# GpSimd's first expert gather waits for the second to last chunk of the weight stream

## The chip, the cores and the metric

The kernel runs on all 8 cores of one Trainium2 chip, with no exchange between them: each core computes 32 of the 256 tokens and reads all the weights itself. The metric is the device time of the slowest core in microseconds. Engines: TensorE (PE), VectorE (DVE), ScalarE (ACT), GpSimd (POOL) and SyncE (SP), which here only starts transfers. The transfers of a core run on its 16 DMA engines.

## The reference

One layer on 256 tokens of width 2048. All matrices are float32.

```python
h = x @ w_in                                   # q, k, v of three attentions and the merge gates
o_a, o_b, o_m = diff_attention(...), nsa_attention(...), memory_attention(...)
y = sum(sigmoid(merge) * (branches @ w_branch)) @ w_out
x = layer_norm(ALPHA * x + y)
# peer_ffn: 8 heads, product keys, 16 of 16384 experts per head and token
q = x @ w_q;  s = q . sub_keys;  two top_k of 16;  top_k of their 256 sums -> experts, gate = softmax
hid = gelu(einsum('cd,chkd->chk', x, u_tab[experts]))
out = einsum('chk,chkd->cd', gate * hid, v_tab[experts])
x = layer_norm(ALPHA * x + out)
```

What matters here is the last part: after the dense weights have been read once, every token picks 128 rows of 8 KB in `u_tab` and 128 rows in `v_tab`.

## The kernel before

**The weight stream.** All dense weights are laid out as 176 chunks of 1 MB (`STREAM`, 128 partitions of 8 KB). SP starts them in order into a ring of 11 buffers (L402). Before chunk n it waits until buffer n - 11 has been multiplied (L398), and until chunk n - 3 has landed (L401), so at most three chunks are in flight. Each buffer has its own landing semaphore `s_ring`. The last 16 chunks are the weights of the expert queries, `("wq0", 0..7)` and `("wq1", 0..7)`: half of the heads each. PE multiplies them at L1101, one chunk being a group of 16 matmuls. The second to last chunk is `("wq1", 6)`, number 174 of the stream from 0, buffer 9.

**The picks.** After `wq0`, DVE finds the first half's experts (`best8`, `picks`) and marks repeated ones (`mark_repeats`, ended by the instruction at L1389, which raises `s_mark`). It goes on with the gates of that half (`gates_of`, whose last and longest instruction is the bf16 product at L1403), with the masks for the coefficient sums (`equal_experts`, L1414), and after `wq1` with the second half's picks.

**The gathers.** POOL starts 64 indirect transfers (`PICKS` = 32 from `u_tab`, then 32 from `v_tab`; L415 to L435): a partition stands for one token and two of the eight heads. Each reads one row of 8 KB for each of 128 partitions, 1 MB. They go into 14 nests: three spare places and the 11 buffers of the stream's ring, which come free as the last chunks are multiplied. A gather waits for the marks of its eight picks (`s_mark`), for its nest (`s_used`, later `s_cut` from PE, `s_dot` from DVE or `s_mixed` from PE), and POOL works strictly in order. The first twelve gathers need only the first half's marks. PE transposes and multiplies the rows of the first half of u (L1065, L1084), DVE takes the dot products of the second half (L1422), and PE mixes the v rows (L1124). Then comes the second layer norm.

Nothing sets an order by costs or due times here: each engine has its list of instructions, and semaphores hold it back.

The order of the two queues on the DMA engines: SP's transfers are on queue q1, POOL's on queue q0.

Of the kernel before, what the change touches and what calls it, by code (L numbers as in the profile page):

```python
# [68 lines left out]
RING = 11  # L69
# [31 lines left out]
SLOT = {x: n for n, x in enumerate(STREAM)}  # L101
# [49 lines left out]
def build(nc, x_t, packed, mem_t, stream, gate_weights, one_row_in, onehot_tab, keys_t, ln_params, band_id, u_tab, v_tab, out):  # L151
    ctx = ExitStack()
    with ctx:
        def sem(name):
            return ctx.enter_context(nc.semaphore(name))
# [11 lines left out]
        def at(off, n, height=P):  # L167
            first, _, tensor = next(x for x in parts if x[0] <= off and off + n <= x[1])
            return tensor[0:height, off - first:off - first + n]
# [149 lines left out]
        s_ring = [sem(f"weights_landed_{s}") for s in range(RING)]  # L319
# [69 lines left out]
        @block.sync  # L389
        def _(sp):  # L390
            for q in range(2):
                part = slice(q * 2048, (q + 1) * 2048)
                sp.dma_start(xt[:, part], x_t[q, :, 0:HW]).then_inc(s_xt[q], 16)
            sp.dma_start(packed_sb, packed).then_inc(s_pack, 16)
            for n in range(SLOTS):
                if n >= RING:

                    sp.wait_ge(s_used, n - RING + 1)  # L398
                if n >= CHUNKS_FLYING:
                    back = n - CHUNKS_FLYING  # L400
                    sp.wait_ge(s_ring[back % RING], 16 * (back // RING + 1))  # L401
                sp.dma_start(ring[n % RING], stream[n, :, 0:HW]).then_inc(s_ring[n % RING], 16)  # L402
            sp.wait_ge(s_norm, 2)
            sp.dma_start(out, final).then_inc(s_out, 16)
            sp.wait_ge(s_out, 16)

        @block.gpsimd
        def _(pool):
            pool.memset(ones, 1.0).then_inc(s_ones, 1)
            pool.memset(eps_sb, LN_EPS)  # L410
            pool.memset(v_cmp, 0.0)
            pool.memset(p_cmp, 0.0).then_inc(s_fill, 1)


            for q in range(2 * PICKS):  # L415
                m = U_ORDER[q] if q < PICKS else V_ORDER[q - PICKS]
                if q < PICKS and m % 8 == 0:
                    pool.wait_ge(s_mark, 1 + m // 8)
                if len(spare) <= q < NEST:
                    pool.wait_ge(s_used, SLOTS - NEST + q + 1)  # L420
                elif q >= NEST:

                    p = BEFORE[q]
                    if p >= PICKS:
                        pool.wait_ge(s_mixed, p - PICKS + 1)
                    elif U_ORDER[p] < TOPK:
                        pool.wait_ge(s_cut, 4 * (U_ORDER[p] + 1))
                    else:
                        pool.wait_ge(s_dot, U_ORDER[p] - TOPK + 1)
                if q == PICKS:  # L430
                    pool.wait_ge(s_hid2c, TURN_GROUP + 1)
                table, pick = (u_tab, pick_u) if q < PICKS else (v_tab, pick_v)
                pool.indirect_dma_start(nest[NEST_OF[q]], None, table, bass.IndirectOffsetOnAxis(  # L433
                    ap=pick[:, m:m + 1], axis=0), bounds_check=EXPERTS - 1,
                    oob_is_err=False).then_inc(s_gath[NEST_OF[q]], 16)  # L435
# [1190 lines left out]
```

## Time and profile before

| | |
|---|---|
| median of 3 runs | 762.38 us (761.97 to 763.19) |
| the profiled execution | 762.93 us |
| its span on the slowest core (7) | 761.1 us |
| spans of the cores | 756.5 to 761.1 us |
| busy share of PE, DVE, ACT, POOL | 81%, 20%, 14%, 12% |
| moved by DMA on core 7 | 253.34 MB, mean 333 GB/s |
| of it q1 (stream) and q0 (gathers) | 187.44 MB and 60.94 MB |

The profiled execution took 1.8 us more than the span of its slowest core, for what lies before the first and after the last instruction. All figures of the trace are of core 7 unless another core is named. "DMA share" is the mean busy share of the 16 DMA engines. A row of the order of time gives the start, the length, the engine, the line, and in brackets how long the engine sat idle before and what ended that; an indirect transfer's length on POOL is the time in which POOL makes it ready, not the time of its data.

### The profile page before, as it was taken

What the parts mean: (1) busy time and instruction counts of PE and PEld (TensorE: products, weight loads), DVE (VectorE), ACT (ScalarE), POOL (GpSimd) and SP (SyncE); (2) the same over time, 40 slices, a digit from 0 to 9 for tenths busy, and PEclk for the clock granted to TensorE, in tenths of its full rate; (3) what the DMA queues carried; (4) which work ended last, traced back from release to release, by engine and by line L of the source; (5) the groups of instructions that cost most, each with busy time, mean ns of one, the idle gap of its engine ahead of it and who ended that gap; (6) DMA issues with size and microseconds to landing.
All of it is one profiled execution on the core that took longest, in us unless ns stands there. A gap on an engine that the chain in (4) does not pass through costs nothing.

```text
span 761.1 us, 8714 instructions; the slowest of 8 cores (756.5 to 761.1 us)
## 1 busy us (share of the span) xinstructions
PE 616.9 (81%) x3723; PEld 253.7 (33%) x3723; DVE 153.6 (20%) x335; ACT 105.5 (14%) x217; POOL 92.0 (12%) x72
## 2 busy tenths in 40 slices
PE   0599989889988999999999667656657899599845
PEld 0134333323333533433544211001224565345200
DVE  0000001000001052200202000001186465863001
ACT  0001201001020020001303101001012455301100
POOL 0000000000000000000000000000033348953310
PEclk9999999999998888888889868555786999989785
DMA  8999999999999999999999999999999999999994
GB/s 266 341 344 332 338 340 340 358 338 346 341 341 337 344 337 335 339 338 346 332 346 341 336 346 332 344 336 337 343 340 339 324 340 335 338 326 347 334 342 156
DMA packets 36821, 253.34 MB, mean 333 GB/s; under 512 B 5110, under 2 KB 5916, under 8 KB 6300
## 3 DMA queue, kind: packets, MB, share of 16 engines
q1 hardware_dynamic: 25920, 187.44, 72.3%
q0 software_dynamic: 9216, 60.94, 23.7%
q10 hardware_dynamic: 1646, 4.40, 1.8%
q8 instruction: 29, 0.48, 0.2%
q14 instruction: 10, 0.08, 0.0%
HBM read 257.90 MB, written 0.26 MB: 339 GB/s over the span
## 4 chain that ended last, share of the span: by engine, by line
DMA 59%; PE 37%; ACT 1%; issue 1%; DVE 1%; SPq 0%; POOL 0%; another core or an unknown queue 0%; POOLq 0%; ACTq 0%
DMA raw_ring<-in_stream 49%; PE ps L701 15%; PE ps L679 5%; PE ps L1065 4%; DMA main<-in_v_tab,work 4%; DMA raw_ring<-in_v_tab,work 4%; PE ps L1050 3%; DMA raw_ring<-in_u_tab,work 3%; PE ps L1084 3%; PE ps L1124 1%; PE ps L837 1%; PE ps L803 1%; PE ps L688 1%; ACT main L448 1%; PE ps L1093 0%
## 5 line engine op out<-in xcount | busy, mean ns | idle before, releaser
L701 PE MATMUL ps<-raw_ring,work 128*128 128x512 f32 x448 | 219.1, 646 | 17.1 <-DMA raw_ring<-in_stream 16.7
L679 PE MATMUL ps<-raw_ring,main 128*32 128x512 f32 x832 | 132.8, 740 | 39.9 <-DMA raw_ring<-in_stream 38.6
L448 ACT ACTIVATE main<-ps 128x512 f32<-128x512 f32 (+7 forms) x152 | 75.4, 521 | 451.9 <-PE ps L701 123.2
L701 PEld LDWEIGHTS ps<-raw_ring,work 128*128 128x128 f32 x448 | 89.5, 205 | 143.7 <-issue 118.7
L433 POOL DMA_INDIRECT main<-in_u_tab,work x9 | 13.8, 1536 | 565.4 <-DVE work L1389 561.1
L679 PEld LDWEIGHTS ps<-raw_ring,main 128*32 128x32 f32 x832 | 21.7, 119 | 126.6 <-DMA raw_ring<-in_stream 82.4
L433 POOL DMA_INDIRECT raw_ring<-in_v_tab,work x26 | 36.9, 1418 | 34.5 <-PE ps L1124 27.8
L1124 PE MATMUL ps<-raw_ring,main 128*32 128x512 f32 x208 | 30.7, 708 | 10.0 <-DMA raw_ring<-in_v_tab,work 8.0
L433 POOL DMA_INDIRECT raw_ring<-in_u_tab,work x23 | 32.6, 1418 | 32.9 <-DVE work L1389 12.6
L1101 PE MATMUL ps<-raw_ring,main 128*32 128x256 f32 x256 | 22.0, 483 | 16.7 <-DMA raw_ring<-in_stream 16.7
L1084 PE MATMUL ps<-main 128*32 128x128 f32 x512 | 27.9, 290 | 7.3 <-ACT main L448 6.9
L1050 PE MATMUL ps<-main 128*96 128x512 bf16 x128 | 29.8, 391 | 0.0
L1422 DVE CUSTOM_DVE_ANT_0 main<-raw_ring,main 128x2048 bf16<-128x2048 f32 x12 | 27.5, 2292 | 10.8 <-DMA raw_ring<-in_u_tab,work 7.6
L1065 PE MATMUL ps<-main,raw_ring 128*128 128x128 f32 x176 | 28.6, 285 | 0.0
L731 PE MATMUL ps<-raw_ring,main 128*32 128x256 f32 x128 | 9.7, 445 | 20.9 <-DMA raw_ring<-in_stream 20.9
L1414 DVE TENSOR_SCALAR main<-main,work 128x2048 bf16<-128x2048 uint16 x32 | 23.7, 764 | 10.6 <-PE ps L1050 5.1
L1065 PEld LDWEIGHTS ps<-main,raw_ring 128*128 128x128 f32 x176 | 19.5, 146 | 6.5 <-issue 6.0
L1327 DVE SCALAR_TENSOR_TENSOR main<-main,ps 128x512 f32<-128x512 f32 x2 | 1.4, 686 | 96.5 <-PE ps L679 48.9
L1050 PEld LDWEIGHTS ps<-main 128*96 128x96 bf16 x128 | 15.9, 127 | 13.9 <-issue 2.8
L1182 DVE COPY main<-ps 128x512 f32<-128x512 f32 x8 | 5.5, 692 | 67.1 <-PE ps L759 67.1
L1101 PEld LDWEIGHTS ps<-raw_ring,main 128*32 128x32 f32 x256 | 8.2, 131 | 29.0 <-DMA raw_ring<-in_stream 21.4
L1124 PEld LDWEIGHTS ps<-raw_ring,main 128*32 128x32 f32 x208 | 5.9, 121 | 35.5 <-DMA raw_ring<-in_v_tab,work 20.9
(223 smaller groups left out, 380.3 us busy)
## 6 DMA issues: line engine op xcount, KB each, us to landing
raw_ring<-in_stream SPq DMA_DIRECT2D x176, 1024.0 KB, 9.2
work<-in_x_t SPq DMA_DIRECT2D x2, 1024.0 KB, 9.5
main<-in_mem_t ACTq DMA_DIRECT2D x1, 2048.0 KB, 21.1
main<-in_keys_t ACTq DMA_DIRECT2D x1, 1024.0 KB
main<-main ACTq DMA_DIRECT2D x24, 32.0 KB, 7.8
main<-in_packed SPq DMA_DIRECT2D x1, 511.0 KB, 18.0
raw_ring<-in_v_tab,work POOLq DMA_INDIRECT x26
main<-in_gates ACTq DMA_DIRECT2D x1, 384.0 KB, 11.9
```

The costliest lines, as they stand in the source:

```text
L433: pool.indirect_dma_start(nest[NEST_OF[q]], None, table, bass.IndirectOffsetOnAxis(ap=pick[:, m:m + 1], axis=0), bounds_check=EXPERTS - 1, ...
L448: return act.activation(dst, src, ACT.Copy, **kw)
L679: last = pe.matmul(ps[ROWS * j:ROWS * (j + 1), bank, :], rows_t, w[:, BAND * j:BAND * (j + 1)], start=first, stop=final)
L701: last = pe.matmul(ps[:, 2 + t, :], x_of[:, 4 * (i % 4) + c, t * P:(t + 1) * P], w[:, c, :], start=i % 4 + c == 0, stop=i % 4 == 3 and c == 3)
L731: last = pe.matmul(ps[ROWS * j:ROWS * (j + 1), 4, 0:M_DH], xq[:, 2 * i + c, :], w[:, c, M_DH * j:M_DH * (j + 1)], start=i + c == 0, stop=i ...
L1050: last = pe.matmul(ps[0:PARTS * ROWS, COEF_BANKS[b], :], gate_at[h][:, k].rearrange("p c r -> p (c r)"), match[m % MATCHES][:, 512 * b:512 ...
L1065: last = pe.transpose(ps[:, 2 + n % 2, P * k:P * (k + 1)], nest[NEST_OF[q]][:, P * c:P * (c + 1)], ident)
L1084: last = pe.matmul(ps[ROWS * k:ROWS * (k + 1), 4, 0:P], rows_of[:, k, i, :], cut[n % 4][:, P * k:P * (k + 1)], start=i == 0, stop=i == 3)
L1101: last = pe.matmul(ps[ROWS * j:ROWS * (j + 1), 1 + h, 0:T], rows_of[:, c % 4, c // 4, :], w[:, k, T * j:T * (j + 1)], start=c == 0, stop=c ...
L1124: last = pe.matmul(ps[ROWS * j:ROWS * (j + 1), MIX_BANK, :], spread[:, m, :], nest[NEST_OF[q]][:, BAND * j:BAND * (j + 1)], start=n == 0, ...
L1414: dve.tensor_scalar(match[m % MATCHES], expert_row[:, 0:SEEN], pick_f[:, h, k:k + 1], None, ALU.is_equal).then_inc(s_match, 1)
L1422: dve.tensor_tensor_reduce(dot_out, nest[NEST_OF[q]], x_rep, 1.0, 0.0, ALU.mult, ALU.add, hidden[:, k:k + 1]).then_inc(s_dot, 1)
```

## The change

POOL's loop gets one more wait ahead of gather 0: the semaphore of the ring's buffer 9 must show its 16th chunk, which is `("wq1", 6)`.

```diff
@@ -416,6 +416,10 @@
                 m = U_ORDER[q] if q < PICKS else V_ORDER[q - PICKS]
                 if q < PICKS and m % 8 == 0:
                     pool.wait_ge(s_mark, 1 + m // 8)
+                if q == 0:
+
+                    n = SLOT["wq1", 6]
+                    pool.wait_ge(s_ring[n % RING], 16 * (n // RING + 1))
                 if len(spare) <= q < NEST:
                     pool.wait_ge(s_used, SLOTS - NEST + q + 1)
                 elif q >= NEST:
```

No instruction moves on any engine. On POOL, before the change, the list from the first gather on reads so (the semaphores waited for in brackets, `repeats_marked` is `s_mark`, `slots_multiplied` is `s_used`):

```order
10 L433 DMA main_51<-in_u_tab,work_50 128x2048 [waits repeats_marked]
11 L433 DMA main_51<-in_u_tab,work_50 128x2048 x2
12 L433 DMA raw_ring_49<-in_u_tab,work_50 128x2048 [waits slots_multiplied] x5
13 L433 DMA raw_ring_49<-in_u_tab,work_50 128x2048 [waits slots_multiplied,repeats_marked]
14 L433 DMA raw_ring_49<-in_u_tab,work_50 128x2048 [waits slots_multiplied] x3
```

And with the change, where the gathers stand at L437 and `weights_landed_9` is the landing of buffer 9:

```order
10 L437 DMA main_51<-in_u_tab,work_50 128x2048 [waits weights_landed_9,repeats_marked]
11 L437 DMA main_51<-in_u_tab,work_50 128x2048 x2
12 L437 DMA raw_ring_49<-in_u_tab,work_50 128x2048 [waits slots_multiplied] x5
13 L437 DMA raw_ring_49<-in_u_tab,work_50 128x2048 [waits slots_multiplied,repeats_marked]
14 L437 DMA raw_ring_49<-in_u_tab,work_50 128x2048 [waits slots_multiplied] x3
```

Only the first gather has a new wait; the eleven behind it in these rows, and all others, stand in the same places and follow it because POOL works in order.

## Rows read from the trace of the kernel before

**Rows 1.** Spans of the cores: span, granted TensorE clock.

```profile
core 1: 760.9 us, clock 0.859
...
core 5: 760.4 us, clock 0.835
core 6: 761.0 us, clock 0.839
core 7: 761.1 us, clock 0.858
```

**Rows 2.** The page: chain that ended last, by engine; DMA in 40 slices.

```profile
DMA 59%; PE 37%; ACT 1%; issue 1%; DVE 1%; SPq 0%; POOL 0%; another core or an unknown queue 0%; POOLq 0%; ACTq 0%
...
DMA  8999999999999999999999999999999999999994
```

**Rows 3.** Stretches: length, busy by engine, clock, DMA share, GB/s.

```profile
562.00:572.00 10.00, 3.14 (x49) 1.18 (x48) 8.87 (x22) 2.19 (x4) 7.90 (x7) 0.97 1.00 346
...
602.00:642.00 40.00, 37.50 (x463) 23.67 (x462) 22.02 (x25) 23.20 (x48) 22.43 (x14) 1.00 1.00 336
...
722.00:740.00 18.00, 9.46 (x56) 1.37 (x56) 0.00 (x0) 0.00 (x0) 2.96 (x3) 0.81 1.00 343
```

**Rows 4.** The chain's last transfer: start, length, what.

```profile
726.34 27.05 DMA raw_ring<-in_v_tab,work
```

**Rows 5.** PE in order of time: the last three chunks multiplied.

```profile
564.82 1.07 PE L1101 MATMUL ps<-raw_ring,main 128*32 128x256 f32 x16 [1.82 <-DMA raw_ring<-in_stream]
567.31 1.07 PE L1101 MATMUL ps<-raw_ring,main 128*32 128x256 f32 x16 [1.42 <-DMA raw_ring<-in_stream]
573.06 1.93 PE L1101 MATMUL ps<-raw_ring,main 128*32 128x256 f32 x16 [4.68 <-DMA raw_ring<-in_stream]
```

**Rows 6.** POOL in order of time: gathers 0, 4, 11, 12 and 18.

```profile
562.48 1.13 POOL L433 DMA_INDIRECT main<-in_u_tab,work  x1 [561.12 <-DVE work L1389]
...
567.66 2.36 POOL L433 DMA_INDIRECT raw_ring<-in_u_tab,work  x1 [0.27 <-issue]
...
578.36 0.99 POOL L433 DMA_INDIRECT raw_ring<-in_u_tab,work  x1 [0.27 <-issue]
591.98 0.99 POOL L433 DMA_INDIRECT raw_ring<-in_u_tab,work  x1 [12.63 <-DVE work L1389]
...
615.23 2.50 POOL L433 DMA_INDIRECT raw_ring<-in_u_tab,work  x1 [11.34 <-DVE work L1422]
```

**Rows 7.** DVE in order of time: two marks, and the gates' last product.

```profile
561.39 0.17 DVE L1389 SCALAR_TENSOR_TENSOR work<-work 128x8 uint32<-128x8 f32 x1
...
567.40 1.76 DVE L1403 TENSOR_TENSOR main<-work,main 128x1536 bf16<-128x1536 bf16 x1
...
591.02 0.17 DVE L1389 SCALAR_TENSOR_TENSOR work<-work 128x8 uint32<-128x8 f32 x1
```

**Rows 8.** DMA queues in 562.48 to 567.1: packets, MB, share of 16 engines.

```profile
q1 hardware_dynamic: 227, 1.66, 100.5%
```

**Rows 9.** The same in 567.1 to 567.3.

```profile
q0 software_dynamic: 3, 0.02, 49.7%
```

**Rows 10.** The same in 567.3 to 576.

```profile
q1 hardware_dynamic: 55, 0.32, 10.7%
```

**Rows 11.** Core 5 in stretches around its gather 18, columns as in rows 3.

```profile
615.00:617.00 2.00, 1.91 (x32) 1.18 (x24) 1.86 (x3) 1.57 (x5) 1.80 (x1) 1.00 0.85 307
617.00:618.50 1.50, 1.50 (x23) 0.93 (x17) 1.50 (x1) 0.98 (x2) 1.23 (x2) 1.00 0.69 257
618.50:619.30 0.80, 0.80 (x13) 0.44 (x12) 0.79 (x2) 0.24 (x1) 0.80 (x1) 1.00 0.66 164
619.30:620.00 0.70, 0.70 (x12) 0.53 (x12) 0.56 (x1) 0.36 (x1) 0.70 (x1) 1.00 0.75 199
620.00:621.00 1.00, 0.99 (x16) 0.59 (x19) 1.00 (x1) 0.82 (x3) 0.73 (x2) 1.00 0.88 328
```

**Rows 12.** Core 5, POOL in order of time: gather 18.

```profile
615.20 2.51 POOL L433 DMA_INDIRECT raw_ring<-in_u_tab,work  x1 [11.34 <-DVE work L1422]
```

## The prediction

> **What bounds the kernel now.** I read the spans of the cores first, then the page's chain and its line of DMA activity, then the stretches after the end of the stream, and last the few microseconds in which the two queues change over. The spans say that three cores are within 0.2 us of the end: 1, 6 and 7 [rows 1]. A delay has to be judged on all of them. The chain is DMA for 59% and PE for 37%, and the DMA line shows full slices to the last but one [rows 2]. In the stretches the share of the 16 DMA engines is 1.00 in 562 to 572, in 602 to 642 and in 722 to 740, at 336 to 346 GB/s [rows 3]. PE meanwhile is busy for 3.1 of 10, 37.5 of 40 and 9.5 of 18 us, and waits for landings at the end. The chain's last transfer takes 27.05 us from POOL's start to its landing [rows 4]: 1 MB takes some 3.1 us at 340 GB/s, so about eight others were ahead of it. From the first gather to the last the kernel is a line of transfers, never dry on core 7. What follows its landing at 726.34 + 27.05 = 753.39 lasts 761.1 - 753.4 = 7.7 us and is not touched. So a microsecond in which the DMA engines have nothing to do moves the end by a microsecond, and nothing that makes PE, DVE or POOL quicker moves it.
>
> **What the change does, step by step.** Only gather 0 gets a wait; eleven gathers that wait for nothing else late stand behind it on POOL, and DVE, PE and SP wait for none of them at this point. SP's queue isn't held.
>
> When is the new wait over? PE takes up the second to last chunk at 567.31, as it lands [rows 5]. POOL starts gather 0 at 562.48, while the mark that released it ended at 561.39 + 0.17 = 561.56: POOL needs 0.92 us from a semaphore to a gather. At gather 12 it is 591.98 - 591.19 = 0.79 [rows 6, 7]. I take 0.85, so gather 0 would start at 568.1 to 568.2, 5.7 us later.
>
> How long does POOL take to make it ready? 1.13 us before. But DVE runs the product at L1403 from 567.40 to 569.16 [rows 7], and the gather that POOL started within it, at 567.66, took 2.36 us where one that meets nothing takes 0.99: it ended 0.87 us after DVE's product did [rows 6]. DVE's work here doesn't depend on gathers, so L1403 stays where it is, and gather 0 now falls into it. Its ready time is then 569.16 + 0.87 = 570.0, not 569.3.
> The Trainium skill has a rule for this, in "DMA: Bandwidth & Descriptors", section "SWDGE vs HWDGE vs iDMA": POOL's descriptor rings are in SBUF, and DVE keeps GpSimd out of it in its 2-port mode. The 2.36 us row agrees.
>
> When does its data begin to flow? Two rows bound it. Under a full stream queue, POOL's row ended at 563.61, q1 alone filled the engines up to 567.1, and the first packets of q0 show in 567.1 to 567.3 [rows 6, 8, 9]: 3.6 us after POOL was done. With a queue that was running dry, on core 5, POOL finished gather 18 at 615.20 + 2.51 = 617.71; the DMA share was 0.66 until 619.3 and was rising after it [rows 11, 12]: 1.6 us. With the change the stream is nearly gone when gather 0 arrives, so the nearer row is core 5's. I take 1.6 and keep 3.6 as the other end. Data from 570.0 + 1.6 = 571.6.
>
> When has the stream run dry? In 567.3 to 576, q1 still took 10.7% of the engines [rows 10], 0.107 x 8.7 = 0.93 us of all sixteen. q0 had carried next to nothing before 567.3, so the same is left with the change, and left alone it is gone by 567.3 + 0.9 = 568.2 (as a mean over engines; the slowest of them ends its share later).
>
> **The sum.** The DMA engines stand idle for 571.6 - 568.2 = 3.4 us that they spent on gathers before. After that the order of transfers is as before, with 3.4 us more: +3.4. The eleven gathers behind come every 1.26 us, and a transfer takes 3.1, so nothing else runs dry: POOL ends gather 11 some 6 to 7 us after 579.4 and then waits for the marks at 591.98 anyhow [rows 6].
> The ends: without the meeting with L1403, 568.1 + 1.13 + 1.6 - 568.2 = 2.6; with it and the long way into the queue, 570.0 + 3.6 - 568.2 = 5.4. Below nothing it can't go by way of the queue, since there are no idle microseconds in rows 3 to win.
>
> What becomes quicker is the last chunk. It landed 5.75 us after the one before it, since gathers shared the engines; the chunk before took 2.49 us [rows 5]. Alone it should land by about 570, some 3 us earlier, and PE's and DVE's second half starts earlier. That is worth nothing on core 7: PE's first transposes would then wait for gather 0 (571.6 + 3.1 and its landing, near 575.5). Where a core does run dry later, it is worth something: core 5's dip around its gather 18 costs it 0.15 x 2 + 0.31 x 1.5 + 0.34 x 0.8 + 0.25 x 0.7 + 0.12 x 1 = 1.3 us of transfer [rows 11], and the release of that gather hangs on DVE's first dot product [rows 12]. A core of this kind would lose some 2 us and not 3.4, but core 5 is not the slowest [rows 1].
>
> Against the profiled execution this gives 762.93 + 3.4 = 766.3. That execution was 0.55 us above the median of the runs, 762.38, and on the median's basis it is 765.8. I forecast 765.8, 0.45% more.
>
> **The rivals.**
> (a) The gap is short and disappears in the noise. It needs data within a microsecond or two of the release, so 569.5 or earlier: 762.38 + 0.9 = 763.3. For it speaks that the slowest DMA engine is still at the last chunk when the others are done, and that what one core leaves idle another may use, if they share a limit; no row here shows whether they do. Against it stand POOL's 0.85 us from semaphore to gather and its 1.13 us, which no row undercuts.
> The Trainium skill gives such a figure ("DMA: Bandwidth & Descriptors", section "Latency and other measured facts": the first byte of a transfer started by GpSimd about 1 us after). By that page, an estimate: 568.1 + 1.0 - 568.2 = 0.9 us, the time of this rival. The trace shows 4.7 us from the start of gather 0 to its first packets [rows 6, 9].
> (b) The change pays. Its place is the second half's chain from the last chunk over DVE's picks and the first dot product to gather 18 at 615.23 [rows 6]: it starts up to 3 us earlier, and if the slowest cores ran dry at that point as core 5 does, their dip would go. That decides only if the gap at the change-over is smaller than the dip. With no gap and a dip of 1.3 us: 761.1. Against it: a share of 1.00 on core 7 in 602 to 642 [rows 3].
> (c) The gap is there and the long way into the queue holds too, or the next masks on DVE delay gathers 1 and 2 as well: 5.4 us, 767.8.
> (d) The wait does nothing, since the chunk had landed anyway. Rows 5 and 6 exclude it: 567.31 is 4.83 us after 562.48.
>
> **How the numbers follow.** The forecast 0.66, (a) 0.19, (b) 0.05, (c) 0.10, (d) nothing. A measurement of this kernel can tell some 0.2%, 1.5 us, from no change. Slower by more than that are the forecast and (c), 0.76. Within it is (a) and about half of (b), whose 1.3 us lies just inside the bound: 0.21. Faster is the rest of (b), 0.03. The range has to reach into (a) at its low end, 763.2, and to 768.0 at its high end, which is (c). The forecast's own range is 2.6 to 4.4 us, 765.0 to 766.8.
>
> **What the profile of the changed kernel would show.** Gather 0 starts 0.8 to 0.9 us after PE takes up the second to last chunk, and takes about 2 us where it meets L1403. The share of the DMA engines falls well below 1 for the first time between the stream and the gathers, with 3 to 4 us missing in 566 to 574, on every core. The last chunk lands about 570. From there the share is back at 1.00 up to 740, and the last landing is later by the same 3.4 us, with 7.7 us behind it. I am wrong if q0 shows packets before 570, if the missing time at the change-over is there and the last landing has not moved (then some slack took it up, and the line of transfers was not the bound), or if the share shows no dip at all.

## The result, and the profile after

The changed kernel takes 766.13 us (median of 17 runs, 764.62 to 774.05), the kernel before on the same chip 763.11 us (17 runs, 761.81 to 773.24). The ratio is 1.0054 [1.0038, 1.0070], so the change costs 0.54%, 4.1 us (2.9 to 5.3). The difference of the two medians is smaller, 3.0 us. The forecast was +3.4 us, 765.8.

The first profile of the changed kernel is of an execution of 774.05 us, with a granted clock of 0.79 on all cores, where the median is 766.13. I therefore read a second execution of the same kernel, called `again` below (768.48 us; the median of its series was 769.21, and of the kernel before in that series 766.39). Its line numbers are 3 higher than in the rows of before: L436 is the gather, L1104 the chunk's multiplication, L1406 the gates' product, L1425 the dot product.

The spans of the cores of `again`, against [rows 1], and from its page the line of DMA activity, against [rows 2]:

```profile
core 1: 765.3 us, clock 0.866
...
core 3: 765.6 us, clock 0.878
...
core 5: 765.0 us, clock 0.835
...
core 7: 766.7 us, clock 0.864
```

```profile
DMA  8999999999999999999999999999979999999994
GB/s 259 342 337 336 337 340 347 357 338 340 337 339 341 342 335 334 342 336 345 335 339 337 334 345 339 333 342 342 340 274 314 340 339 336 325 338 336 339 344 166
```

One slice of the 40 has fallen from 9 to 7. It is the 30th, 556 to 575 us, and it moved 274 GB/s where the slices before it moved 340. The next one moved 314. The other digits of the DMA line read as before.

The same place on core 7 of `again`, PE, POOL and DVE in order of time. They answer to [rows 5, 6, 7]:

```profile
568.84 1.94 PE L1104 MATMUL ps<-raw_ring,main 128*32 128x256 f32 x16 [1.75 <-DMA raw_ring<-in_stream]
...
571.26 1.94 PE L1104 MATMUL ps<-raw_ring,main 128*32 128x256 f32 x16 [0.49 <-DMA raw_ring<-in_stream]
...
569.77 1.22 POOL L436 DMA_INDIRECT main<-in_u_tab,work  x1 [568.41 <-DMA raw_ring<-in_stream]
...
567.40 1.76 DVE L1406 TENSOR_TENSOR main<-work,main 128x1536 bf16<-128x1536 bf16 x1
```

The second to last chunk is taken up at 568.84, and POOL, idle for 568.41 us, is released by that landing and starts at 569.77. The last chunk follows 2.42 us after (571.26), where it took 5.75 before. The stretches of the same core (length, busy time of PE, PEld, DVE, ACT, POOL, granted clock, DMA share, GB/s), against [rows 3]:

```profile
568.00:569.00 1.00, 0.17 (x4) 0.17 (x8) 1.00 (x1) 0.00 (x0) 0.00 (x0) 0.50 0.87 369
569.00:570.00 1.00, 1.00 (x12) 0.43 (x12) 0.97 (x5) 0.00 (x0) 0.23 (x1) 0.50 0.35 147
570.00:571.00 1.00, 0.77 (x8) 0.00 (x0) 0.96 (x3) 0.00 (x0) 0.99 (x1) 0.50 0.06 25
571.00:572.00 1.00, 0.74 (x8) 0.40 (x12) 1.00 (x2) 0.00 (x0) 0.74 (x1) 0.50 0.00 0
572.00:573.00 1.00, 1.00 (x12) 0.20 (x4) 0.18 (x1) 0.00 (x0) 0.73 (x2) 0.50 0.13 16
573.00:574.00 1.00, 0.49 (x6) 0.29 (x2) 0.00 (x0) 0.39 (x1) 0.73 (x2) 0.50 0.72 188
574.00:576.00 2.00, 1.46 (x18) 0.59 (x16) 0.00 (x0) 0.39 (x1) 1.73 (x2) 0.50 0.97 356
...
602.00:642.00 40.00, 39.77 (x495) 25.04 (x488) 18.54 (x22) 25.25 (x52) 17.67 (x11) 1.00 0.99 341
```

The share goes 0.87, 0.35, 0.06, 0.00, 0.13, 0.72: 0.13 + 0.65 + 0.94 + 1.00 + 0.87 + 0.28 = 3.9 us in which all sixteen engines could have carried something and did not. In 602 to 642 the share is 0.99. The share that is missing between 560 and 590, as length times one minus the share, is the measure used from here on. It is at most 0.2 us on every core of the profile of before; in `again` it is 2.3, 4.4, 2.1, 5.4, 2.2, 4.3, 2.5 and 3.9 us on cores 0 to 7 (mean 3.4), and in the first profile of the change 3.2, 3.2, 4.5, 3.3, 2.7, 3.3, 1.8 and 3.5 (mean 3.2).

The end of the chain of `again`, against [rows 4] (start, length, what):

```profile
733.10 26.04 DMA raw_ring<-in_v_tab,work
```

The last landing is at 759.14 where it was at 753.39: 5.7 us later. Of that 1.5 us is the stream of this execution, which reached the second to last chunk at 568.84 and not at 567.31 [rows 5], and 3.9 us is the gap; 0.3 us is left. What follows the landing is 766.7 - 759.1 = 7.6 us, as before.

One core of two executions is little to rest on, so the same is read on all eight. From the moment at which PE takes up the second to last chunk to the end of the last gather packet, the mean over the cores is 184.6 us in the kernel before, 188.2 in the first profile of the change and 188.0 in `again`. That is 3.6 and 3.4 us more, where 3.2 and 3.4 us of share are missing. For a wait that sits one chunk later (`chunk7` below) it is 190.6, 6.0 us more, with 5.3 missing.

### The profile page after: what moved, and what is told of

It is laid out like the page before. It is cut to its first block, busy times and chain, and to the rows that moved or that the text cites. A ratio compares the mean times of both kernels' runs of the same rounds, so it can differ in the third digit from the quotient of the medians.

```text
span 772.3 us, 8715 instructions; the slowest of 8 cores (756.9 to 772.3 us)
## 1 busy us (share of the span) xinstructions
PE 663.2 (86%) x3723; PEld 271.6 (35%) x3723; DVE 153.0 (20%) x335; ACT 105.7 (14%) x217; POOL 86.6 (11%) x72
## 4 chain that ended last, share of the span: by engine, by line
PE 58%; DMA 36%; another core or an unknown queue 1%; issue 1%; ACT 1%; POOL 1%; DVE 1%; SPq 0%; POOLq 0%
DMA raw_ring<-in_stream 29%; PE ps L705 27%; PE ps L683 9%; PE ps L1054 4%; PE ps L1069 3%; DMA raw_ring<-in_v_tab,work 3%; PE ps L1128 3%; DMA raw_ring<-in_u_tab,work 3%; PE ps L1088 2%; PE ps L789 1%; PE ps L841 1%; PE ps L807 1%; PE ps L877 1%; PE ps L895 1%
## 5 line engine op out<-in xcount | busy, mean ns | idle before, releaser
L705 PE MATMUL ps<-raw_ring,work 128*128 128x512 f32 x448 | 243.9, 708 | 1.7 <-DMA raw_ring<-in_stream 1.7
L683 PE MATMUL ps<-raw_ring,main 128*32 128x512 f32 x832 | 138.8, 780 | 24.0 <-DMA raw_ring<-in_stream 22.8
L705 PEld LDWEIGHTS ps<-raw_ring,work 128*128 128x128 f32 x448 | 97.5, 223 | 144.0 <-issue 138.9
L437 POOL DMA_INDIRECT main<-in_u_tab,work x9 | 12.2, 1351 | 583.0 <-DMA raw_ring<-in_stream 570.1
L683 PEld LDWEIGHTS ps<-raw_ring,main 128*32 128x32 f32 x832 | 23.5, 123 | 111.7 <-issue 55.9
L1128 PE MATMUL ps<-raw_ring,main 128*32 128x512 f32 x208 | 32.4, 739 | 9.6 <-DMA raw_ring<-in_v_tab,work 8.9
L437 POOL DMA_INDIRECT raw_ring<-in_v_tab,work x26 | 33.9, 1303 | 43.4 <-PE ps L1128 33.9
L437 POOL DMA_INDIRECT raw_ring<-in_u_tab,work x23 | 30.9, 1344 | 24.0 <-DVE work L1426 11.3
L1105 PE MATMUL ps<-raw_ring,main 128*32 128x256 f32 x256 | 23.2, 514 | 10.5 <-DMA raw_ring<-in_stream 10.5
L1426 DVE CUSTOM_DVE_ANT_0 main<-raw_ring,main 128x2048 bf16<-128x2048 f32 x12 | 27.5, 2294 | 12.6 <-DMA raw_ring<-in_u_tab,work 9.6
L735 PE MATMUL ps<-raw_ring,main 128*32 128x256 f32 x128 | 10.8, 487 | 19.6 <-DMA raw_ring<-in_stream 19.6
L1088 PEld LDWEIGHTS ps<-main 128*32 128x32 f32 x512 | 10.8, 112 | 27.6 <-ACT main L452 15.8
L1069 PE MATMUL ps<-main 128*128 128x128 f32 x80 | 17.4, 359 | 1.3 <-DMA main<-in_u_tab,work 1.3
```

What stands on the lines that cost most here:

```text
L683: last = pe.matmul(ps[ROWS * j:ROWS * (j + 1), bank, :], rows_t, w[:, BAND * j:BAND * (j + 1)], start=first, stop=final)
L705: last = pe.matmul(ps[:, 2 + t, :], x_of[:, 4 * (i % 4) + c, t * P:(t + 1) * P], w[:, c, :], start=i % 4 + c == 0, stop=i % 4 == 3 and c == 3)
L735: last = pe.matmul(ps[ROWS * j:ROWS * (j + 1), 4, 0:M_DH], xq[:, 2 * i + c, :], w[:, c, M_DH * j:M_DH * (j + 1)], start=i + c == 0, stop=i ...
L1069: last = pe.transpose(ps[:, 2 + n % 2, P * k:P * (k + 1)], nest[NEST_OF[q]][:, P * c:P * (c + 1)], ident)
L1088: last = pe.matmul(ps[ROWS * k:ROWS * (k + 1), 4, 0:P], rows_of[:, k, i, :], cut[n % 4][:, P * k:P * (k + 1)], start=i == 0, stop=i == 3)
L1105: last = pe.matmul(ps[ROWS * j:ROWS * (j + 1), 1 + h, 0:T], rows_of[:, c % 4, c // 4, :], w[:, k, T * j:T * (j + 1)], start=c == 0, stop=c ...
```

## Experiments

All ratios are to the kernel before, run in turns with it on the same chip; in brackets is the 95% interval. The runs came in three series with chips of their own, and the median of the kernel before was 766.39, 764.98 and 764.82 us in them, so numbers are compared within a series and by ratio between them.

### First series: where the wait sits

`again` is the changed kernel itself. The other three move its wait. Diffs are against the changed kernel.

**`again`**, no edit.

> The changed kernel itself, for a second profile beside the runs of the others. Theory A (the cost is the stretch without transfers between the stream and the gathers): +2.5 to +4 us (ratio 1.003 to 1.005) and 2.5 to 4 us of missing DMA share between 560 and 580 on every core, nothing missing from 580 to 740 on most. Theory B (a good part of the cost comes later, by a lower TensorE clock in 580 to 620 and a second dry spell near 620, as on cores 1 and 3 of the first profile): the second dry spell is there again on the slowest core and the clock in 580 to 620 is near 0.76 again.

Measured: 1.0054 [1.0032, 1.0076], 769.21 us. The ratio is the same on another chip (2.8 us by the medians), and its profile is the one shown above. Of theory A's 2.5 to 4 us on every core, the mean held and the single cores did not: they range from 2.1 to 5.4. Of theory B, a second dry spell on the slowest core, nothing shows in this profile: core 7 misses 0.3 us in 605 to 635, and the most is 0.9, on core 0. The first profile does show one, 1.9 us on core 1, its slowest, and 1.2 on core 3. So a late dip comes on top of the gap in some executions.

**`chunk5`**, the wait is one chunk earlier.

```diff
-                    n = SLOT["wq1", 6]
+                    n = SLOT["wq1", 5]
```

> Gather 0 waits for chunk 5 of wq1, one before the change's. That chunk lands 2.5 to 3 us earlier. Theory A: the missing share shrinks by the same 2.5 to 3 us and by what the product on VectorE no longer holds up, so 0 to 1 us are missing in 560 to 580, and the time is the kernel's before within 1 us. Theory B, and a theory that any wait here costs something: most of the 3 us stays.

Measured: 1.0016 [0.9999, 1.0033], 767.55 us. The stretch of core 7 that holds the change-over, and a later stretch of core 1:

```profile
560.00:590.00 30.00, 24.26 (x253) 13.40 (x251) 25.48 (x80) 11.42 (x22) 15.68 (x15) 0.83 1.00 338
```

```profile
605.00:635.00 30.00, 29.34 (x364) 18.62 (x363) 17.41 (x21) 18.41 (x38) 14.32 (x7) 1.00 0.83 272
```

At the change-over the share is 1.00 (at most 0.4 us missing on every core). So a wait that ends 2.7 to 3.1 us earlier is free of the gap: the stream's last two chunks cover POOL's way from the semaphore to the first packets. What is left of the loss, 0.16%, can't be told from nothing. The second row was not expected: core 1 has 30 x 0.17 = 5.1 us missing in 605 to 635. It is the slowest core of this profile, 765.0 us. Theory A's time, within 1 us of the kernel before, is missed by 0.2.

**`chunk7`**, the wait is one chunk later, for the last one.

```diff
-                    n = SLOT["wq1", 6]
+                    n = SLOT["wq1", 7]
```

> Gather 0 waits for the last chunk of the stream. That lands about 2.5 us after the one of the change. Theory A: 2.5 us more are missing, 5.5 to 6.5 in all in 560 to 580, and the time is 2 to 3 us over the changed kernel's, 5 to 6.5 us over the kernel before. If what a core leaves idle is made up elsewhere, the step from the change is under 1 us.

Measured: 1.0086 [1.0056, 1.0116], 773.11 us. Core 7, the slowest:

```profile
569.00:571.00 2.00, 0.27 (x8) 0.18 (x12) 1.93 (x3) 0.00 (x0) 0.00 (x0) 1.00 0.78 328
571.00:573.00 2.00, 0.89 (x16) 0.23 (x8) 1.93 (x7) 0.00 (x0) 0.00 (x0) 0.65 0.11 45
573.00:575.00 2.00, 1.83 (x16) 0.60 (x16) 1.02 (x2) 0.00 (x0) 0.89 (x1) 0.50 0.00 0
575.00:577.00 2.00, 1.02 (x12) 0.50 (x12) 0.00 (x0) 0.77 (x2) 1.46 (x3) 0.50 0.00 0
577.00:580.00 3.00, 0.86 (x16) 0.38 (x8) 2.01 (x12) 0.00 (x0) 2.46 (x3) 0.50 0.89 265
```

Missing are 0.4 + 1.8 + 2.0 + 2.0 + 0.3 = 6.5 us; over the cores 4.5 to 6.6, a mean of 5.3 where `again` has 3.4. By the ratios the kernel pays 0.32% more than `again`, 2.4 us, for 1.9 us more of idle DMA engines. With `chunk5`, `again` and `chunk7` the idle time at the change-over is about 0.3, 3.4 and 5.3 us. The loss is 1.2, 4.1 and 6.6 us by the ratios and 1.2, 2.8 and 6.7 us by the medians. So the loss rises and falls with the idle time, at about its size. Whether something of up to a microsecond comes on top is not shown: the two ways of reading the times differ by as much, and `chunk5` has its late dip besides.

**`second`**, the wait stands ahead of gather 1, and gather 0 starts as before.

```diff
-                if q == 0:
+                if q == 1:
```

> Gather 0 goes as in the kernel before and the wait for chunk 6 of wq1 stands ahead of gather 1. Its 1 MB is 3 us of work for the DMA engines, which fills the stretch that the change leaves empty. Theory A: under 1 us missing in 560 to 580, the time within 1 us of the kernel before, though eleven of the twelve early gathers are as late as in the change. A theory by which the lateness of the gathers or the disturbed clock costs: +2 to +4 us as in the change.

Measured: 1.0061 [1.0035, 1.0087], 770.63 us. This is the result that did not fit. With 1 MB of gather 0 in hand, the queue should not run dry while POOL waits, and it does not. The change-over of core 1, and then the stretches in which the loss sits:

```profile
560.00:590.00 30.00, 15.55 (x134) 8.08 (x134) 18.19 (x61) 5.63 (x10) 12.60 (x12) 0.61 1.00 334
...
615.00:618.00 3.00, 3.00 (x42) 1.92 (x38) 2.83 (x9) 1.59 (x4) 0.00 (x0) 1.00 0.98 325
618.00:621.00 3.00, 3.00 (x39) 2.02 (x36) 2.87 (x3) 1.94 (x4) 0.00 (x0) 1.00 0.47 183
621.00:624.00 3.00, 2.90 (x39) 1.76 (x37) 2.85 (x3) 2.05 (x5) 2.34 (x1) 1.00 0.04 16
624.00:627.00 3.00, 3.00 (x40) 1.90 (x39) 2.86 (x3) 1.73 (x4) 2.46 (x3) 1.00 0.54 142
```

The share is 1.00 through the change-over and falls to 0.04 fifty microseconds later: 0.1 + 1.6 + 2.9 + 1.4 = 6.0 us missing, on the slowest core, 768.8 us. POOL of the same core shows which gather comes late (L437 and L1426 are the gather and the dot product here):

```profile
607.95 0.99 POOL L437 DMA_INDIRECT raw_ring<-in_u_tab,work  x1 [6.75 <-PE ps L1069]
621.66 2.51 POOL L437 DMA_INDIRECT raw_ring<-in_u_tab,work  x1 [12.71 <-DVE work L1426]
```

It is gather 18. It waits for DVE's first dot product, because its nest holds the rows of gather 12. In the profile of before it starts at 611.1 to 615.5 us on the eight cores, here on core 1 at 621.66, and by then the line of transfers is used up. Nothing else may pass it, since POOL works in order. This is the place of rival (b) with the opposite sign: I had asked whether the dip there could go, and not whether it could grow.

So there were now two theories of the loss: the idle time at the change-over, and the idle time at gather 18.

### Second series: is the late dip real, and can it be taken away?

**`before_again`**, the kernel before against itself, for its profile.

> The kernel before once more, for a profile in the company of the others. The first group of runs showed a second loss: near 620 us the gathers run dry on cores whose PE chain is late (core 1 of the run with the wait ahead of gather 1 lost 6.4 us there, core 0 3.5). Theory C: this dry spell belongs to the kernel before too, and depends on how late PE is; then cores 0, 1 or 3 show 1 to 6 us of missing DMA share in 605 to 635 here, with none at the change-over. Theory D: the moved gathers cause it; then the kernel before shows under 1.5 us on every core, as in its first profile.

Measured: 0.9994 [0.9977, 1.0010], 764.99 against 764.98 us. The dip is in the kernel before too. Core 1, its slowest (763.9 us), the stretch and gather 18 (L434 and L1423 here):

```profile
605.00:635.00 30.00, 29.73 (x366) 18.85 (x358) 17.41 (x21) 18.59 (x39) 16.77 (x9) 1.00 0.96 309
```

```profile
617.00 2.51 POOL L434 DMA_INDIRECT raw_ring<-in_u_tab,work  x1 [11.34 <-DVE work L1423]
```

Missing are 1.4, 1.0 and 1.4 us on cores 1, 2 and 3. In the profile on which the prediction rests only core 5 showed it [rows 11, 12]. One execution had made a common thing look like a matter of one core that isn't the slowest.

**`second_again`**, the kernel `second` once more.

> The kernel with the wait ahead of gather 1 once more. Theory A as it stood said within 1 us of the kernel before and fell with +4.2 us (ratio 1.0061). If that was the chance of that group, the ratio is now under 1.002. Theory D: again 1.004 to 1.008, with a dry spell of 3 to 6 us near 620 on the slowest core.

Measured: 1.0048 [1.0026, 1.0070], 769.50 us. Core 1 again misses 6.2 us in 605 to 635 (2.1, 1.9 and 1.6 us on cores 3, 2 and 0), with gather 18 at 622.95:

```profile
605.00:635.00 30.00, 29.81 (x360) 18.97 (x358) 16.72 (x22) 17.54 (x37) 11.94 (x6) 1.00 0.79 268
```

**`gates_wait`**, the changed kernel with the gates of the first half moved behind the masks, so that the product at L1407 stands later.

```diff
-                    gates_of(0)
                     by_block = ident.rearrange("p (a b) -> p a b", b=BLOCK)
...
                     equal_experts(0, 3)
+                    gates_of(0)
```

> The changed kernel, with VectorE's gates of the first half (their last product is the 1.76 us that hold up gather 0) moved behind the three mask products, so that gather 0 meets the masks or nothing. If the meeting with that product is worth the 0.8 us of the prediction: POOL makes gather 0 ready in 1.1 to 1.5 us and not 2.0, and the missing share at the change-over is 0.5 to 0.9 us less than in the changed kernel. If it is worth nothing: no difference in the missing share. The time follows by as much, which is hardly to be told from noise.

Measured: 1.0031 [1.0014, 1.0047], 767.17 us. Core 7, POOL and DVE:

```profile
568.35 1.14 POOL L437 DMA_INDIRECT main<-in_u_tab,work  x1 [566.99 <-DMA raw_ring<-in_stream]
569.75 0.99 POOL L437 DMA_INDIRECT main<-in_u_tab,work  x1 [0.27 <-issue]
571.01 1.52 POOL L437 DMA_INDIRECT main<-in_u_tab,work  x1 [0.27 <-issue]
...
569.91 1.76 DVE L1407 TENSOR_TENSOR main<-work,main 128x1536 bf16<-128x1536 bf16 x1
```

On this core the product now meets gather 2, on the others one of gathers 1 to 3, and gather 0 is ready after 1.13 to 1.29 us on all cores, where `again` has 1.13 to 1.94 (mean 1.15 against 1.39). The idle time at the change-over is 1.9 to 4.3 us, mean 2.9 against 3.4, which is the low end of what was expected; the two ranges overlap (2.1 to 5.4 in `again`). In the time the two can't be told apart: 1.0031 against 1.0054, with intervals that overlap.

**`nest`**, the kernel before with another order of nests, so that gather 18 waits for PE's transposes of gather 4's rows and not for the dot product.

```diff
-LATER_U = [0, 1, 2, 3, 12, 13, 4, 1, 5, 2, 6, 12, 7, 13, 8, 1, 5, 9]
+LATER_U = [0, 1, 2, 3, 4, 12, 13, 1, 5, 2, 6, 12, 7, 13, 8, 1, 5, 9]
```

> The kernel before, with gather 18 put into the nest that PE's transposes of gather 4 free and gathers 19 and 20 into the two that VectorE's first dot products free (before: gathers 18 and 19 behind the dot products, 20 behind PE). Gather 18 then starts near 606 and not 615. Theory C (a dry spell near 620 is in the kernel before and costs on the slowest core): no missing share in 605 to 635 and 1 to 4 us faster (ratio 0.995 to 0.999). If the dry spell is not in the kernel before, no change.

Measured: 1.0089 [1.0062, 1.0116], 772.00 us, slower. Core 1, the slowest (767.0 us), stretches and POOL:

```profile
605.00:635.00 30.00, 29.33 (x363) 18.51 (x363) 17.42 (x21) 18.35 (x38) 15.74 (x9) 1.00 1.00 336
...
645.00:650.00 5.00, 4.99 (x70) 3.13 (x62) 4.71 (x5) 3.15 (x7) 0.31 (x1) 1.00 0.08 34
```

```profile
649.69 0.99 POOL L433 DMA_INDIRECT raw_ring<-in_u_tab,work  x1 [14.86 <-PE ps L1065]
```

The dip at gather 18 is gone (1.00 in 605 to 635), and a larger one stands at 640 to 655: 7.9 us on core 1, 8.9 on core 3, 4.5 and 4.3 on cores 0 and 2. That was a fault of my edit. It moved more waits than the one I meant, and one of them I hadn't followed: nest 13 is now taken by gather 20, whose rows PE transposes very late, and gather 27 wants that nest. The mechanism holds all the same, at another place: a gather that comes late empties the line of transfers, and the kernel pays for it.

### Third series: only the three waits exchanged

**`swap`**, the kernel before, with the waits of gathers 18, 19 and 20 exchanged and the later nests renamed so that every other gather waits for what it waited for.

```diff
-LATER_U = [0, 1, 2, 3, 12, 13, 4, 1, 5, 2, 6, 12, 7, 13, 8, 1, 5, 9]
-FIRST_V = [10, 6, 11, 12, 7, 0, 13, 8, 3, 1, 4, 5, 9, 2]
+LATER_U = [0, 1, 2, 3, 4, 12, 13, 1, 5, 2, 6, 4, 7, 12, 8, 1, 5, 9]
+FIRST_V = [10, 6, 11, 4, 7, 0, 12, 8, 3, 1, 13, 5, 9, 2]
```

> The kernel before with only the waits of gathers 18, 19 and 20 exchanged: 18 goes behind PE's transposes of gather 4, 19 and 20 behind VectorE's first two dot products, and the nests' names are exchanged in all later gathers, so that each of these waits for the same event as before. (The earlier try of this, with 0.9% lost, moved gather 27 behind PE's transposes of gather 14, and lost 4 to 9 us near 645.) Theory C/D (the dry spell near 620 is the lateness of gather 18 against the line of transfers): at most 0.5 us missing in 605 to 635 on every core, nothing near 645, and 0 to 1.5 us faster than the kernel before. If nothing changes near 620, the theory is wrong.

Measured: 0.9966 [0.9946, 0.9986], 763.63 against 764.82 us. It is the one kernel of this study whose interval lies below the kernel before. The size is not settled: by the medians it is 1.2 us, 0.16%, and the fastest executions of the two are alike (762.94 and 762.89). What is gone are the long ones: nine of 35 executions of the kernel before are over 767 us, the longest of `swap` is 764.64. Core 1, stretches and gathers 18 and 19:

```profile
605.00:635.00 30.00, 30.00 (x328) 18.65 (x326) 16.88 (x20) 16.33 (x34) 13.18 (x9) 0.81 0.99 335
635.00:660.00 25.00, 22.66 (x230) 13.31 (x222) 16.79 (x15) 12.40 (x24) 19.71 (x13) 0.81 0.99 327
```

```profile
603.07 0.99 POOL L433 DMA_INDIRECT raw_ring<-in_u_tab,work  x1 [3.85 <-PE ps L1065]
612.88 2.83 POOL L433 DMA_INDIRECT raw_ring<-in_u_tab,work  x1 [8.81 <-DVE work L1422]
```

Gather 18 is issued at 603.07, after PE, and 1 MB more (3.1 us of transfer) is in the line when POOL stops for the dot product, now at gather 19. The missing time in 605 to 635 is at most 0.4 us on every core, and behind it the share is 0.99 or 1.00 in 635 to 740 on every core. So the fault of `nest` was in the nests it exchanged and not in an earlier gather 18.

**`swap_second`**, `swap` with the wait ahead of gather 1.

> The wait ahead of gather 1, with the same exchange. If its loss of 4 us was the dry spell alone, the loss goes with it: missing share under 1.5 us in 605 to 635 (6.2 to 6.4 before on core 1, 3 us of it can be covered by the gather moved ahead), and the time within 2 us of the kernel before. If it lost its time elsewhere, it stays 3.5 us or more above.

Measured: 0.9999 [0.9976, 1.0023], 765.83 us. Against `swap` in the same series that is 0.33% more, against `second` (1.0061, 1.0048) it is 0.5 to 0.6% less. On cores 0 to 3 of its profile at most 0.5 us is missing in 605 to 635. Cores 4 to 7 miss 1.9 to 3.4 us, more than the 1.5 that was expected at most. Their granted clock is 0.787 to 0.824 in this execution (769.97 us, the longest of twelve), against 0.841 to 0.853 on cores 0 to 3, and what of their dip is due to the wait is not shown.

**`swap_wait`**, `swap` with the change itself.

> The changed kernel with the same exchange. Its loss is the stretch without transfers at the change-over by theory A, and its own dry spell was near nothing on most cores: it stays 2.5 to 4 us above the kernel before, within 1 us of the changed kernel. If the dry spell had a part in the change's loss, this gains more than 1 us on the changed kernel.

Measured: 1.0028 [1.0004, 1.0052], 767.49 us, that is 0.62% above `swap`. The idle time at the change-over is 2.3 to 3.9 us (mean 3.0), and at most 0.4 us is missing in 605 to 635. With the late dip out of the way, the change still costs 0.62% of 764 us, 4.7 us, by the ratio of the two ratios, and 3.9 us by the medians: the gap of 3.0, and 0.9 to 1.7 us more that I can't name. Against the changed kernel (1.0054) it gains 0.26%, 2.0 us, by the ratios, and next to nothing by the medians (1.0040 and 1.0037 there, 1.0035 here). The expectation had put the line at 1 us: more than that would give the dry spell a part in the change's loss. The intervals overlap, so this stays undecided.

**`swap_chunk5`**, `swap` with the wait for `("wq1", 5)`.

> The wait for chunk 5 of wq1 with the same exchange. It has no empty stretch at the change-over, but lost 1.2 us by a dry spell of 5.2 us on core 1. With the dry spell covered it is level with the kernel before, -1 to +0.5 us; by a theory that the last chunk's earlier landing is worth something it would be the fastest of all, 1 us or more faster than the kernel before.

Measured: 0.9990 [0.9965, 1.0014], 764.22 us. No stretch of any core misses more than 0.7 us. `swap` alone has 0.9966, and the intervals overlap: whether a wait without a gap costs something by itself isn't decided.

### What stays open

Why gather 18 is later when POOL has waited. The first dot product and PE's first transposes come late on those cores. ACT and PE of core 1 in `second`:

```profile
584.50 1.08 ACT L452 ACTIVATE main<-ps 128x512 f32<-128x512 f32 x2 [8.11 <-remote]
```

```profile
577.45 1.97 PE L1069 MATMUL ps<-main 128*128 128x128 f32 x8
585.15 0.65 PE L1088 MATMUL ps<-main 128*32 128x128 f32 x8 [5.72 <-ACT main L452]
```

PE's first transposes are shown in 577.45 to 579.42, and ACT takes their result up only at 584.50, 7.0 us after their start and with no releaser that the trace names ("remote"). PE then waits 5.72 us for ACT. On most cores this step takes about 1.15 us; it took 3.1 to 3.3 us on cores 5 and 7 of the profile of before and on core 3 of `before_again`, 3.8 us on core 1 of `chunk5`, the core with its dip, 4.6 and 3.4 us on cores 2 and 1 of `second_again`, and 7.5 us on core 3 of `second`. It is not the whole reason: core 1 of the first profile of the change misses 1.9 us at the late place with this step at 1.15 us. Its clock in 575 to 600 is 0.56. PE's clock is low on most of these cores. Core 1 in 575 to 600, of `before_again`, `nest` (no wait in either), `second` and `again` (a wait), in this order:

```profile
575.00:600.00 25.00, 18.23 (x169) 11.07 (x169) 16.68 (x59) 7.99 (x16) 9.41 (x10) 0.80 0.99 340
```

```profile
575.00:600.00 25.00, 20.32 (x214) 12.11 (x206) 18.33 (x60) 9.76 (x20) 9.29 (x9) 0.88 1.00 339
```

```profile
575.00:600.00 25.00, 18.52 (x169) 11.31 (x170) 14.70 (x50) 7.97 (x17) 9.89 (x10) 0.69 0.99 329
```

```profile
575.00:600.00 25.00, 17.76 (x161) 10.76 (x158) 15.39 (x53) 7.61 (x15) 12.64 (x14) 0.63 0.99 313
```

The mean granted clock is 0.80 and 0.88 without a wait, 0.69 and 0.63 with one. That is no rule, though. The same stretch of core 1 in `swap_wait`, which has the wait of the change:

```profile
575.00:600.00 25.00, 24.91 (x280) 15.47 (x277) 17.86 (x53) 13.59 (x29) 13.96 (x13) 0.96 0.99 322
```

It is 0.90 in `swap_second` and 1.00 in `swap_chunk5`, both with a wait. In these three it is cores 4 to 7 that have the lower clocks (0.66 to 0.79 in `swap_wait`; in `swap`, without a wait, they have 0.74 to 0.87). In the stretches of `again` above, the clock is the lower of the two levels (0.50, 1.2 GHz) from 568 to 576, where PE had stood idle between chunks and then for gather 0. But core 7 of the kernel before is at 0.50 as well, from 572 to 584, after idling for its last chunk. Whether the later start of PE brings the lower clock, and whether the 7 us are matmuls still running past their recorded ends or something else, no run here tells: I had none in which PE was kept busy over the change-over. With the line of transfers as the bound, a lower clock would cost nothing until a gather waits for PE or for what stands behind it. Gather 18 is such a place.

## Why the prediction was right, and where it was not

**The bound.** Right. "A microsecond in which the DMA engines have nothing to do moves the end by a microsecond": idle times of about 0.3, 3.4 and 5.3 us gave losses of 1.2, 4.1 and 6.6 us (1.2, 2.8 and 6.7 by the medians), the mean way from the second to last chunk to the last gather packet grew by 3.4 us in `again`, and on core 7 of `again` the last landing moved by the stream's 1.5 us, the gap's 3.9 and 0.3 us more.

**When the wait is over.** Nearly right. The wake-up was put at 0.85 us; from the landing of the chunk to the start of gather 0 it is 0.98 us on every core of `again`, of the first profile and of `gates_wait`. 0.13 us too little, and nothing hangs on it.

**The time to make gather 0 ready.** The mechanism is right, its weight was not. I took the meeting with DVE's product for certain and put gather 0's readiness 0.7 us later for it. In `again` it happens on cores 0 to 3, on core 3 nearly as described:

```profile
570.58 1.94 POOL L436 DMA_INDIRECT main<-in_u_tab,work  x1 [569.22 <-DMA raw_ring<-in_stream]
...
569.76 1.76 DVE L1406 TENSOR_TENSOR main<-work,main 128x1536 bf16<-128x1536 bf16 x1
```

DVE ends at 571.52 and POOL at 572.52, 1.0 us later; I had 0.87. But on core 7 the stream was later by 1.5 us in this execution and DVE's product was not, so gather 0 began 0.6 us after it ended, and took 1.22. I had fixed the meeting from one execution, in which gather 0 would begin 0.7 us into the product, while the landing of the chunk moves by more than that from core to core (566.0 to 569.6 in `again`). As a mean over the cores the meeting is worth 1.39 - 1.15 = 0.24 us, `again` against `gates_wait`.
On the rule that I cited for it, of the 2-port mode: the 2.36 us row did not bear it out, since the instruction is a TENSOR_TENSOR, and the Trainium skill, in "SBUF — State Buffer", section "Who interferes with whom", says that this operation has no 2-port mode, that with both inputs in SBUF it holds up a GpSimd instruction that reads SBUF, and that it would leave descriptor generation alone (which the page marks as inferred). The traces show more than one row. Wherever a gather starts within this product it ends 0.86 or 0.87 us after it, on every core of all the profiles, and gather 0 ends about 1.0 us after it, however early or late in the product it started. A gather that starts before the product, by 0.02 to 0.57 us in the cases found, keeps its 0.99 us (gather 0 its 1.13). The measurement decides: the product does hold the gather up, by which port no run here tells.

**From POOL's row to the first packets.** The weakest term, and it missed on every core, though its mean missed by 0.35 us only. I took 1.6 us from one row and kept 3.6 as the other end. Read off the packets of the trace it is 0.70 or 0.71 us on four cores of `again` (0, 2, 4, 6) and 1.26, 2.16, 1.91 and 1.87 us on cores 1, 3, 5 and 7. The mean is 1.25 in `again` and 1.10 in the first profile. The 3.6 us under a full stream queue [rows 6, 8, 9] did not come back: with the stream nearly gone nothing stands ahead of the gather. Rival (c) rested on it and falls; its other condition, masks that delay gathers 1 and 2, is worth under 0.3 us, since gather 1 took 1.06 to 1.27 us in `again` instead of 0.99. Why the even cores of this chip take 0.7 us and the odd ones 1.3 to 2.2 is open; in the first profile it is cores 1, 3, 4 and 6 that take 0.7.
The Trainium skill's figure ("DMA: Bandwidth & Descriptors", section "Latency and other measured facts", about 1 us to the first byte of a transfer started by GpSimd), which stood beside rival (a), doesn't agree. From the start of gather 0 to its first packet it is 1.22 + 1.87 = 3.1 us on core 7 of `again` and 1.84 us on the best core.

**What the stream still had.** I took 0.93 us of all sixteen engines; behind the landing of the second to last chunk it is 0.4 to 1.5 us in `again`, mean 0.87, and 1.08 as the mean of the first profile. Right as a mean.

**The sum.** By the same terms, from the landing to the first gather packet and less what the stream still had, core 7 of `again` has 0.98 + 1.22 + 1.87 - 0.67 = 3.4 us, the very number forecast, with a shorter readiness and a longer launch. The mean over its cores is 2.8. (The 0.67 is an amount for all sixteen engines. The slowest of them carried a last stream packet until 570.88, so that nothing at all moved for 2.0 us only.) The missing share is about 0.6 us more (mean 3.4). Of that 0.5 us lies behind the first gather packet, because the sixteen engines do not begin together, and 0.1 before the landing; I had put neither into the sum. So 3.4 us came out of errors that offset each other: readiness too long by about 0.5 us as a mean of `again` and launch by 0.35, the wake-up too short by 0.13, and 0.6 us left out. That the number fits so well is luck; that the gap is of this size is not. The kernel pays 4.1 us [2.9, 5.3] by the ratio.

**What the change would give back.** I had the last chunk 3 us earlier relative to its forerunner (it is: 2.42 us after it and not 5.75) and the second half's chain earlier, worth up to 1.3 us on cores that run dry. The earlier chunk did not bring gather 18 forward on core 7 of `again`:

```profile
619.10 3.03 POOL L436 DMA_INDIRECT raw_ring<-in_u_tab,work  x1 [19.86 <-DVE work L1425]
```

It started at 619.10, 3.9 us later than in [rows 6], 1.5 us of it the stream's. The share in 602 to 642 is 0.99 all the same, since the transfers ahead of it are as much later. That is how I read it, and not something a run shows by itself: the gap is paid once, and the place behind it mostly keeps its distance (the first profile of the change still has a dip of 1.9 us there, on core 1). In `second` and `chunk5`, where there is no gap, the line was not delayed but on some cores the chain to gather 18 was, and the dip opened. I had not seen that a wait could cost at that place, and expected under 1 us of `second`; it cost 4.7 us by the first series and 3.7 by the second. With `swap` under it the cost falls to 0.33% against `swap`. The sign I had named, 3 to 4 us missing on every core, was too narrow as well: it is 2.1 to 5.4 us in `again` and 1.8 to 4.5 in the first profile.

**The rivals.** (a), the gap is short: out, 3.4 us of missing share on the mean core. (Its price was loose: data by 569.5 would be a gap of 1.3 us by the prediction's own terms, and not 0.9. Both lie below the interval.) (b), the change pays: out, though its place proved real; taking the dip away in another way (`swap`) is worth 0.34% by the ratio and 0.16% by the medians. (c) and (d): out, by the launch times and by the wait of 568.41 us that the chunk's landing ended.

## What to carry to other kernels

Where the DMA queues are the bound, a start signal must come earlier than the queue runs dry by the whole way from the semaphore to the first packet: here 0.98 + 1.1 to 2.3 + 0.7 to 2.2 us. A wait for the third to last chunk was nearly free, and one for the second to last cost 3 to 4 us. Look for every later place where the issuing engine stops for a slower chain, on all cores and in more than one profiled execution; a place with a margin of a microsecond can turn into a loss with a change ahead of it, as gather 18 did. Where buffers are handed on from a table, exchange whole chains of reuse: `nest` moved one entry and lost 0.9%, `swap` moved the same entry with its successors and won 0.34% (0.16% by the medians).

## What the runs showed that I had not expected

With a wait for one of the stream's last two chunks, gather 0's first packets come 0.7 us after POOL's row on some cores and 1.0 to 2.2 us on others, on the same chip at the same moment of the program, and the set of cores differs from one execution to another.

The result of PE's first transposes reached ACT 7.0 and 7.5 us after their recorded start on two cores of `second`, where 1.15 us is usual. The records of the matmuls themselves show nothing of it.

The mean granted clock of cores 0 to 3 in 575 to 600 was 0.74 to 0.84 in `before_again` and 0.60 to 0.70 in `again`, while cores 4 to 7 of `again` had 0.85 to 0.97. The change doesn't touch an instruction of PE. In the third series it was the other way about: 0.87 to 0.96 on cores 0 to 3 of `swap_wait` and 0.66 to 0.79 on cores 4 to 7.

DVE's product holds a gather that starts within it, and not one that has started before it: the first ends 0.86 us after the product (gather 0 about 1.0), wherever in the product it began.
